# Where the norm's root is multiplied in: before the projections or after them

**Profile.** How to read it: one execution, slowest core, us unless ns; L and a number is a source line. 1 busy time by engine, 2 the same in 40 slices (tenths; PEclk the granted TensorE clock), 3 DMA queues, 4 the chain that set the end, 5 groups by cost and what they waited for, 6 DMA issues and landing times.

```text
span 607.4 us, 8523 instructions; the slowest of 8 cores (599.2 to 607.4 us)
## 1 busy us (share of the span) xinstructions
PE 574.6 (95%) x2744; PEld 467.1 (77%) x2744; DVE 473.4 (78%) x597; ACT 341.4 (56%) x401; POOL 101.7 (17%) x89
## 2 busy tenths in 40 slices
PE   5989999999899999999999999999959899999995
PEld 2688887877687788788888788888838666888884
DVE  3988999689868766657697786778697997899883
ACT  3655264653725454453545653676468747787771
POOL 2000001762511041401311501050132000000000
PEclk9889999999999999999999999999979999999998
DMA  8953014735114111131147548446599998999970
GB/s 231 312 180 105 2 69 141 122 122 57 48 16 55 36 37 69 36 36 69 41 140 202 153 159 204 135 152 205 164 312 340 346 262 301 316 337 351 343 252 35
DMA packets 22157, 98.56 MB, mean 162 GB/s; under 512 B 2466, under 2 KB 2786, under 8 KB 16354
## 3 DMA queue, kind: packets, MB, share of 16 engines
q1 hardware_dynamic: 19730, 93.79, 47.5%
q10 hardware_dynamic: 2384, 4.23, 6.5%
HBM read 97.45 MB, written 0.56 MB: 161 GB/s over the span
## 4 chain that ended last, share of the span: by engine, by line
PE 78%; DVE 9%; DMA 5%; issue 4%; ACT 3%; DVEq 0%; SPq 0%; ACTq 0%
PE ps L1296 12%; PE ps L1298 12%; PE ps L1297 12%; PE ps L1304 9%; PE ps L1305 8%; PE ps L1307 8%; DMA lraw<-wp 3%; PE ps L1406 3%; PE ps L1420 2%; PE ps L1526 2%; PE ps L1546 2%; PE ps L1422 1%; DVE xr L895 1%; DVE llo L1171 1%; DVE h_all L903 1%
## 5 line engine op out<-in xcount | busy, mean ns | idle before, releaser
L1296 PE MATMUL ps<-h_all,whi 128*128 128x512 f32 (+1 forms) x336 | 134.0, 399 | 1.4 <-DVE craw L946 1.1
L1298 PE MATMUL ps<-h_all,wlo 128*128 128x512 f32 (+1 forms) x336 | 131.0, 390 | 0.0
L1297 PE MATMUL ps<-h_all,whi 128*128 128x512 f32 (+1 forms) x336 | 130.8, 389 | 0.0
L936 DVE SCALAR_TENSOR_TENSOR cacc<-praw,cols_sb,cacc 128x1024 f32<-128x1024 f32 x80 | 110.5, 1381 | 9.8 <-ACT cacc L571 1.5
L1171 DVE TENSOR_TENSOR llo<-lraw,lhi 128x2048 fp32r<-128x2048 f32 x45 | 101.7, 2303 | 11.6 <-ACT lhi L766 11.3
L917 DVE TENSOR_TENSOR wlo<-wraw,whi 128x1024 fp32r<-128x1024 f32 x76 | 98.0, 1330 | 14.7 <-ACT whi L529 14.5
L529 ACT CAST whi<-wraw 128x1024 fp32r<-128x1024 f32 x76 | 77.8, 1047 | 26.8 <-DMA wraw<-wp 23.2
L766 ACT CAST lhi<-lraw 128x2048 fp32r<-128x2048 f32 x45 | 84.0, 1910 | 6.1 <-DMA lraw<-wp 4.4
L1296 PEld LDWEIGHTS ps<-h_all,whi 128*128 128x128 f32 x336 | 63.6, 189 | 17.7 <-issue 5.9
L1298 PEld LDWEIGHTS ps<-h_all,wlo 128*128 128x128 f32 x336 | 63.6, 189 | 12.8
L1297 PEld LDWEIGHTS ps<-h_all,whi 128*128 128x128 f32 x336 | 63.6, 189 | 11.9
(11 more groups left out here) (234 smaller groups left out, 987.9 us busy)
## 6 DMA issues: line engine op xcount, KB each, us to landing
lraw<-wp SPq DMA_DIRECT2D x45, 1024.0 KB, 11.8
wraw<-wp SPq DMA_DIRECT2D x76, 512.0 KB, 6.1
seg<-cum_d ACTq DMA_DIRECT2D x16, 256.0 KB, 7.6
xr<-xt SPq DMA_DIRECT2D x4, 640.0 KB, 12.8
xr<-xt SPq DMA_DIRECT2D x4, 384.0 KB, 6.4
post<-post SPq DMA_DIRECT2D x2, 512.0 KB, 8.2
x_res<-x_own SPq DMA_DIRECT2D x1, 512.0 KB, 9.0
out<-result SPq DMA_DIRECT2D x2, 256.0 KB, 2.2
```

Of the source, the lines that this page charges most:

```text
L936: ins = ve.scalar_tensor_tensor(dst[:], src[:, :, j:j + CHUNK], w(j), dst[:], ALU.mult, ALU.add)
L1296: te.matmul(dst, wh[:, w], cols_(h_hi, k), start=k == 0, stop=False, skip_group_check=True)
L1297: te.matmul(dst, wh[:, w], cols_(h_lo, k), start=False, stop=False, skip_group_check=True)
L1298: ins = te.matmul(dst, wl[:, w], cols_(h_hi, k), start=False, stop=k == KT - 1, skip_group_check=True)
```

**Starting point.**

| what | us |
|---|---|
| time, median of 3 | 608.2 |
| the profiled execution's own time, and its span on the slowest core | 608.97, 607.4 |
| spans of the eight cores | 599.2 to 607.4 |
| busy over the span: TensorE, VectorE, ScalarE, GpSimd | 574.6, 473.4, 341.4, 101.7 |
| first part of x in SBUF | 8.9 |
| 47.0 to 59.4 us: TensorE busy, VectorE busy (of 12.40) | 11.62, 12.24 |
| VectorE's sums of squares, block 0 (L871, L873) | 1.7 + 2.3 |
| the same, block 1 | 2.5 + 3.3 |
| 130 to 340 us: TensorE busy, VectorE busy (of 210.00) | 206.70, 153.81 |
| 150 to 162 us: TensorE busy, VectorE busy (of 12.00) | 10.08, 9.51 |

**Computes.**

```python
def rmsnorm(x, w):
    xf = x.astype(jnp.float32)
    y = xf * lax.rsqrt(jnp.mean(xf * xf, axis=-1, keepdims=True) + EPS)
    return (y * w.astype(jnp.float32)).astype(x.dtype)
...
        h = rmsnorm(x, pre_mix_norm[i])
        proj = h @ w_in[i]
        z, xBC, dtf_raw, dtb_raw, q, k, v, gate_a, gate_b = _split_cols(proj, IN_SIZES)
        xBC = jax.nn.silu(depthwise_conv(xBC, conv_w[i], conv_b[i]))
        xs, Bm, Cm = _split_cols(xBC, (SSD_D_INNER, SSD_GN, SSD_GN))
...
        dt_f = jax.nn.softplus(dtf_raw + dt_bias_f[i])
...
        y = rmsnorm(y * jax.nn.silu(z), ssd_norm[i])
        y_ssd = y @ w_ssd_proj[i]
...
        y_attn = windowed_gqa(q, k, v, attn_sink[i]) @ w_attn_proj[i]
        mix = (jax.nn.sigmoid(gate_a) * y_ssd + jax.nn.sigmoid(gate_b) * y_attn) @ w_out[i]
```

**Modification.** x times the norm's weight is split and projected; the root is multiplied in after the products. ScalarE's copy into the high half takes the weight as scale, and VectorE's low half is (x times weight) minus the high half. The sums of squares go to GpSimd. The spread root is kept in SBUF as `rs`; VectorE moves the tiles out of PSUM with a multiplication by `rs` (`evict`), and scales C and dt; ScalarE scales V, q, z and the gates by each token's root as it moves them, GpSimd scales K. Squares, roots and the second spread come later in the engines' lists, and two weight pieces ahead of the second block of x in the order of loading.

```diff
@@ SyncE
+            sp.dma_start(cols[:], cols_d).then_inc(S("cols_landed"), 16)
             for u in range(XQ):
                 x_load(u)
-            sp.dma_start(cols[:], cols_d).then_inc(S("cols_landed"), 16)
...
-            for n in range(3):
+            for n in range(5):
                 piece(n)
             x_load(XQ)
+            piece(5)
             x_load(XQ + 1)
-            piece(3)
+            piece(6)
             x_load(XQ + 2)
             x_load(XQ + 3)
-            piece(4)
@@ GpSimd
-            pool.wait_ge(S("h_lo_done"), NB * XQ)
             gp.memset(zeros[:], 0.0).then_inc(S("zeros_done"), 1)
+            def sum_squares(b, part):
+                total, new, n = sq[b][0], sq[b][part], b * (2 * XQ - 1) + 2 * part
+                pool.wait_ge(S("x_squared"), b * XQ + part + 1)
+                if part:
+                    pool.wait_ge(S("sq_sum"), n - 1)
+                    gp.tensor_tensor(new[:, 0, :], new[:, 0, :], total[:, 0, :], ALU.add).then_inc(S("sq_sum"), 1)
+                    pool.wait_ge(S("sq_sum"), n)
+                gp.tensor_tensor(total[:, 0, :], new[:, 0, :], new[:, 1, :], ALU.add).then_inc(S("sq_sum"), 1)
+            for b in range(2):
+                for part in range(XQ):
+                    sum_squares(b, part)
+            pool.wait_ge(S("kv_moved"), 2)
+            pool.wait_ge(S("rs_done"), 1)
+            gp.tensor_tensor(k_t[:], k_t[:], rs[:, 0:3 * CHUNK].unsqueeze(1).to_broadcast((P, 2, 3 * CHUNK)), ALU.mult
+                             ).then_inc(S("k_scaled"), 1)
@@ ScalarE
             def h_high(u):
                 b, ks, c = x_part(u)
-                act.wait_ge(S("hx_done"), (u + 1) * QK)
-                sc.copy(h_hi[:, ks, c], xr[b][:, ks, :]).then_inc(S("h_hi_done"), 1)
+                act.wait_ge(S("cols_landed"), 16)
+                act.wait_ge(S(f"x_landed{u}"), 16)
+                for k in range(ks.start, ks.stop):
+                    sc.activation(h_hi[:, k, c], xr[b][:, k, :], ACT.Copy, scale=cols[:, COL_NORM + k:COL_NORM + k + 1]
+                                  ).then_inc(S("h_hi_done"), 1)
+            def rs_move(b):
+                act.wait_ge(S("h_lo_done"), NB * XQ)
+                act.wait_ge(S("x_squared"), NB * XQ)
+                act.wait_ge(S("rms_spread"), b + 1)
...
-            def tile_move(i, b):
...
-                sc.copy(praw[i % 2][:, b * JB:(b + 1) * JB, PAD:PAD + CHUNK], tiles_4(ps[:, b, :])).then_inc(S("tile_in"), 1)
...
+            for u in range(XQ):
+                h_high(u)
+            hi(0)
+            hi(1)
+            hi(2)
+            square_x(0)
+            hi(3)
+            square_x(1)
+            hi(PIECE["c", 0] + LEAD)
+            square_x(2)
+            square_x(3)
+            h_high(XQ)
+            hi(PIECE["c", 1] + LEAD)
+            h_high(XQ + 1)
+            hi(PIECE["c", 2] + LEAD)
+            k_move(0)
+            root_x(0)
+            h_high(XQ + 2)
+            h_high(XQ + 3)
+            k_move(1)
+            hi(PIECE["c", 3] + LEAD)
             act.wait_ge(S("wdt_landed"), 16)
             sc.copy(whl[:, :, 0:HH], wdt[:]).then_inc(S("wdt_hi"), 1)
+            for u in range(XQ, 2 * XQ):
+                square_x(u)
+            hi(PIECE["k", 0] + LEAD)
+            v_moves()
+            rs_move(0)
+            dt_move(0)
+            hi(PIECE["k", 1] + LEAD)
+            hi(PIECE["v", 0] + LEAD)
+            dt_move(1)
+            root_x(1)
+            rs_move(1)
+            hi(PIECE["v", 1] + LEAD)
...
@@ VectorE
-            def h_part(b, part):
...
-                    ve.scalar_tensor_tensor(xk, xk, cols[:, COL_NORM + k:COL_NORM + k + 1], spread_ps(b), ALU.mult, ALU.mult
...
+            def h_low(u):
+                b, ks, c = x_part(u)
+                for k in range(ks.start, ks.stop):
+                    dve.wait_ge(S("h_hi_done"), b * KT + k + 1)
+                    ins = ve.scalar_tensor_tensor(h_lo[:, k, c], xr[b][:, k, :], cols[:, COL_NORM + k:COL_NORM + k + 1],
+                                                  h_hi[:, k, c].bitcast(F32), ALU.mult, ALU.subtract)
+                ins.then_inc(S("h_lo_done"), 1)
+            def evict(i, b):
+                if b < NB - 1:
+                    dve.wait_ge(S("blk_done"), (NB - 1) * i + b + 1)
+                else:
+                    dve.wait_ge(S("piece_done"), PIECE["tile", i] + 1)
...
+                ve.tensor_tensor(praw[i % 2][:, b * JB:(b + 1) * JB, PAD:PAD + CHUNK], tiles_4(ps[:, b, :]),
+                                 tiles_4(rs[:, b * BW:(b + 1) * BW]), ALU.mult).then_inc(S("tile_in"), 1)
...
+                link(ve.tensor_tensor(craw[:], craw[:], around, ALU.mult))
...
+            for u in range(XQ):
+                h_low(u)
             lo(0)
             lo(1)
-            dve.wait_ge(S("cols_landed"), 16)
-            h_block(0)
             lo(2)
+            c_sum(0)
             lo(3)
-            c_sum(0)
+            c_sum(1)
             lo(LEAD)
...
+            lo(PIECE["c", 3] + LEAD)
+            dve.wait_ge(S("wdt_hi"), 1)
+            ve.tensor_tensor(whl[:, :, HH:2 * HH], wdt[:], whl[:, :, 0:HH].bitcast(F32), ALU.subtract).then_inc(S("wdt_lo"), 1)
+            lo(PIECE["tile", 0])
...
+            scale_c()
+            conv_c((0, 1, 2))
             mean_x(1)
             spread_x(1)
...
+            for n in range(PIECE["tile", 0] + 1, PIECE["tile", 0] + LEAD):
                 lo(n)
...
+            conv_c((3, 4))
             dt_chain()
             for i in range(1, STEPS):
                 if i > 1:
+                    evict(i, 0)
                     lo(PIECE["tile", i] + LEAD)
...
+                if i > 1:
+                    evict(i, 1)
                 if i != SUM_DT:
                     turned_out(i - 1)
@@ TensorE
+            keep_warm(7, 6)
+            for g in range(G):
+                c_tiles((g,))
+            k_tile(0)
             rms_sum(0)
-            keep_warm(7, 1)
+            k_tile(1)
             rms_spread(0)
-            keep_warm(7, 5)
-            for gs in ((0, 1), (2,), (3,)):
-                c_tiles(gs)
-            k_tile(0)
-            rms_sum(1)
-            k_tile(1)
-            rms_spread(1)
             v_rows()
...
+            rms_sum(1)
             tile_block(0, 0)
             tile_block(0, 1)
```

More of the change, by code:

```diff
@@ L198, in build_program @@
     dist = const("dist", [P, 3 * CHUNK])
+    zeros = at("zeros", [P, P], room(2 * P), BF16)
     side = at("side_sb", [1, len(MAYBE)], room(4 * len(MAYBE)), I32)
@@ L211, in build_program @@
     b_tok = at("b_tok", [P, NT, STATE], r1 + 20 * K)
-    zeros = at("zeros", [P, 2 * P], r1 + 24 * K, BF16)
+    rs = at("rs", [P, L], r1 + 24 * K)
     q_t = at("q_t", [P, KT, CHUNK], r1 + 28 * K)
@@ L349, in x_load @@
                 sp.dma_start(xr[b][:, ks, :], xt_d[b][:, ks, :]).then_inc(S(f"x_landed{u}"), 16)
+            sp.dma_start(cols[:], cols_d).then_inc(S("cols_landed"), 16)
             for u in range(XQ):
                 x_load(u)
-            sp.dma_start(cols[:], cols_d).then_inc(S("cols_landed"), 16)
             sp.dma_start(rows[:], rows_d[0:1, :].to_broadcast((P, N_ROWS))).then_inc(S("rows_landed"), 16)
             sp.dma_start(side[:], side_d).then_inc(S("side_landed"), 16)
-            for n in range(3):
+            for n in range(5):
                 piece(n)
             x_load(XQ)
+            piece(5)
             x_load(XQ + 1)
-            piece(3)
+            piece(6)
             x_load(XQ + 2)
             x_load(XQ + 3)
-            piece(4)
             sp.dma_start(wdt[:], wdt_d).then_inc(S("wdt_landed"), 16)
-            for n in range(5, NP1):
+            for n in range(7, NP1):
                 piece(n)
@@ L543, in h_high @@
                 b, ks, c = x_part(u)
-                act.wait_ge(S("hx_done"), (u + 1) * QK)
-                sc.copy(h_hi[:, ks, c], xr[b][:, ks, :]).then_inc(S("h_hi_done"), 1)
+                act.wait_ge(S("cols_landed"), 16)
[7 more added lines that the diff above has]
+                act.wait_ge(S("rms_spread"), b + 1)
+                if b == 0:
+                    sc.copy(rs[:, 0:3 * CHUNK], spread_ps(0)).then_inc(S("rs_done"), 1)
+                else:
+                    sc.copy(halves(rs[:, 3 * CHUNK:L]), spread_ps(1)).then_inc(S("rs_done"), 1)
             def dt_move(b):
@@ L600, in dt_exp @@
             def dt_exp():
-                act.wait_ge(S("dt_dve"), 2)
+                act.wait_ge(S("dt_dve"), 3)
                 sc.activation(dt_e[:], dt_e[:], ACT.Exp).then_inc(S("dt_exp_done"), 1)
@@ L609, in v_moves @@
                 act.wait_ge(S("piece_done"), PIECE["v", 1] + 1)
-                sc.copy(v_sb[:, 0:2, :].rearrange("p c e -> p (c e)"), ps[:, 0, :]).then_inc(S("kv_moved"), 1)
-                sc.copy(v_sb[:, 2, :], ps[:, 1, 0:KVD]).then_inc(S("kv_moved"), 1)
+                act.wait_ge(S("rtok_done"), 1)
+                act.wait_ge(S("wdt_lo"), 1)
+                for c in range(3):
```

(110 more changed lines are left out.)

**Forecast.** The prediction took VectorE to bound the kernel up to the first projection tile. It summed 608.2 - 13 (lead kept at the first transposes) + 3.5 (evictions) = 598.7 us, with a range of 592 to 606 us.

**Effect.** The kernel now needs 0.78% more time.

The changed kernel takes 613.6 us (median; 611.9 to 614.5), the kernel before 608.1 us beside it: ratio 1.0078, 95% interval 1.0054 to 1.0102. It is slower by 0.8%, where 598.7 us were forecast. Runs in which the cores of one die showed a lower clock for TensorE, and took longer, are left out of every time and median here.

The account below looks back on a forecast made before the run.

Parts of the forecast that it names:

- VectorE bounds the kernel up to the first tile: Head, up to the first projection tile: TensorE waits for VectorE's squares, products and low halves of x; loop starts at 64.20 us.
- The tile loop starts near 46 to 48 us: End of the head: with projections started on unnormalised x, the tile loop starts 16 to 18 us sooner.
- The sums of squares go to GpSimd: Head: about 9.8 us of sums of squares leave VectorE for GpSimd, besides products of 6.6 and 4.5 us taken off.
- VectorE has no idle time from 59 us to the first transposes: Before the first transposes at 88.02 us: VectorE is full and gets scaling, another wait and evictions, so not all lead lasts.
- The first transposes wait about 3 us; 13 us of lead remain: First transposes: the first convolution ends some 13 us sooner, the transposes wait about 3 us for it, 13 us remain.
- 40 evictions, 27 us in all; most fit into idle time; 3 to 4 us: After the first transposes: 40 evictions of about 0.69 us, VectorE about 75% busy; 3 to 4 us charged in attention steps.
- The strongest way to the other side: each of 19 steps stretches by 0.7 us, 611 us: Tile loop: 19 steps stretch 0.7 us or more, GpSimd traffic slows VectorE, over 13 us given back; slower had chance 0.10.
- The late half moves as a whole: Late half of the kernel: untouched by the change, it moves as a whole.

**Why the prediction was wrong.**

Main cause: the change brings TensorE to the tile loop 7.5 us sooner (55.4 us instead of 62.9), where 16 to 18 us were forecast, and VectorE's list behind that point gives all of it back and more. Two things lengthen that list. The first is seven additions on GpSimd, by the time they end and by what they do to VectorE's operations beside them: with six of the seven left out the kernel took 608.4 us instead of 613.6, of which 4 to 5 us are theirs. The second is the evictions, VectorE's moves of the tiles out of PSUM with the multiplication by the root: with all 40 made plain copies by ScalarE, without the root, it took 606.8 us, and with only the eight of tiles 0 to 3 made so, 608.5 us. (The edited kernels ran on other chips than the changed one, where the kernel before took 608.0 us, or 608.9 for the run with eight; 608.1 beside the changed kernel.) With the seven additions back on VectorE and all moves on ScalarE it took 605.6 us, 2.4 below the 608.0 us of the kernel before on that chip. So these two costs together are worth some 8 us, and turn a small gain into a loss. The 605.6 us are still 6.9 us above the forecast, and the loop then starts at 54.2 us, some 7 us later than the forecast had it: that is the rest of the miss, and no run took it away.

Point by point:

- "VectorE bounds the kernel up to the first tile": right as a reading of the kernel before. The products and additions that were taken off VectorE no longer stand in the chain of waits. But 20.9 us were taken off it and the loop started 7.5 us sooner: other limits stood close behind.
- "The tile loop starts near 46 to 48 us": wrong, it starts at 55.4 us (62.9 before). This is the first step that failed. The forecast had C start at 15 us and 31 to 33 us from there to the loop. C started at 18.5 us, K at 26.9, V at 36.9, dt at 45.8: 37.0 us from C to the loop. The last 2.6 of them lie between dt's last matmul and the first of the tiles, where TensorE waits 1.1 us for the additions on GpSimd and then sums over channels. C started behind matmuls on ones that wait, on the profiled core, for a tiny load that lands at 12.3 us. But they are not what set it: with five of the last six left out, on top of the two changes just named, C started at 16.4 us instead of 17.8, waited within itself for the low half of a weight piece (1.9 to 3.7 us on seven of eight cores), and the loop started at 53.8 us instead of 54.2. So the forecast had the first weights split too early: they don't let C run through from 15 us.
- "The sums of squares go to GpSimd": the forecast took them off VectorE and gave GpSimd's own time no price. That is the second failed step. Those of the larger block took 14.4 us there from first to last, were the last wait before the loop, and stretched VectorE's operations beside them by 6.4 us. The risk was named only as traffic slowing the loop's steps, not the C convolution ahead of them. Four tensor-scalars of 128x128 took 1.29 us each on average beside GpSimd's work, on every core, and 0.34 us with the additions moved. With six additions left out, an operation of 128x528 that began 0.04 us ahead of GpSimd's multiplication of K kept its 0.71 us, and two small ones behind it took 1.90 us instead of 0.43: the one that comes second gives way. The Trainium skill has the rule, in "SBUF — State Buffer", section "Who interferes with whom": VectorE's second pair of ports is also GpSimd's only one, and for an operation with two inputs in SBUF, or in a mode that uses both ports, whoever issues first shuts the other out for its whole instruction. The trace agrees: `stack`, an operation of 0.22 us with two inputs in SBUF, took 1.58 us beside an addition and, with the additions moved, 1.86 us beside the multiplication of K (2.5 us). The Trainium skill's "GPSIMD Engine Reference", section "Engine selection", calls GpSimd about twice as slow as VectorE for a two-input operation; here an addition of 128x640 took 1.58 and 2.20 us on average, by line, against 0.82 us, 1.9 to 2.7 times.
- "VectorE has no idle time from 59 us to the first transposes": nearly right (the trace has 1.0 us of waits there), though the rows cited for it show only when the transposes start.
- "The first transposes wait about 3 us; 13 us of lead remain": 0.4 us remained, and the wait was 2.7 us on the profiled core. The wait was sized well, the lead was not. Of the 12.6 us that are missing, 4.6 come back with both costs taken away (81.7 us instead of 86.3). The other 8 are for the most part the later start of the loop, which even then was at 54.2 us.
- "40 evictions, 27 us in all; most fit into idle time; 3 to 4 us": each at 0.69 us and 27.4 us in all was right. Between the transposes of tiles 0 and 4 TensorE lost 3.5 us against before, over tiles 4 to 14 another 0.8 us. But the term stood for the attention steps only and gave those of the dt chain no price of their own: with all 40 moved to ScalarE the transposes of tile 0 came 1.8 us sooner and those of tile 3 4.8 us, and the kernel's time fell by 6.8 us. The idle time was there, from tile 5 on, where TensorE lost only 0.8 us in nine tiles. The average of 75% had hidden that VectorE had little of it early on: 27.8 of the 30 us from 130 to 160 us were busy on the profiled core of the changed kernel, and 25.6 already before.
- "The strongest way to the other side: each of 19 steps stretches by 0.7 us, 611 us": the time came near, by luck, as the way did not: the loop's steps from tile 5 to tile 13 kept their length. Nor do 19 steps of 0.7 us give 611 us: 608.2 - 13 + 13.3 is 608.5, and GpSimd's share, which would have to make up the rest, had no number.
- "The late half moves as a whole": nearly. From tile 14 to the last matmul the changed kernel needed 262.4 us, before 260.4 us. Whether the evictions carry these 2 us isn't settled. The four traces with evictions in the late tiles have 260.0 to 262.4 us there, and the four without 259.5 to 260.4; each is of a single execution.

**What to carry to other kernels.**

Moving work off the busiest engine onto an idle one costs what the idle engine needs for it, on the path from its last input to its first reader, and what it does to the busy engine meanwhile; price both before counting the gain. Price added work where the receiving engine has no idle time: here 8 of 40 equal evictions carried most of their cost, and a busy share averaged over 200 us hid them. When an operand is taken off the start of a chain, add up what the next engine in it has to do from then on, and what that engine waits for: here TensorE reached the tile loop 8 us later than forecast, through later weights, a longer list and a wait for the moved additions.

**What the runs showed of the hardware.**

Two-input additions on GpSimd and small operations on VectorE lengthen each other. VectorE's tensor-scalar of 128x128 took 1.29 us beside GpSimd's additions and its multiplication of K, on all eight cores of three runs, and 0.34 us in the runs with these additions left out or moved. GpSimd's additions of one shape took between 1.6 and 3.0 us.

The order of issue decides who is lengthened. With the additions moved to VectorE, `stack` fell behind the start of GpSimd's multiplication of K, which took 2.5 us, and grew from 0.22 to 1.86 us, ending within 0.1 us of it. With six additions left out, `stack` ran ahead of the multiplication and took 0.21 us; an operation of 128x528 that began 0.04 us before the multiplication kept its 0.71 us, and the next two small ones took 1.90 us instead of 0.43. The multiplication itself took 2.4 us there, against 1.8 us in the changed kernel.
